# Tile sums of squares on VectorE, a root between two weight splits, and the output set by transposes: an encoder layer on one core

## What was changed

Sum for x: VectorE adds the squares' tiles in two groups of four, as ScalarE finishes each half, into `csum` and into `csum_b` (the first tile of `lru_u`); TensorE then does one matmul with ones on each, into one bank, in place of eight. Twelve small matmuls with no reader go ahead of it. Sum for the memory: VectorE adds its eight tiles after the first norm, and one matmul follows, in place of eight. VectorE makes its constants (`iota_f`, `iota_c`, `roff`, `sel_base`, `job_e`) after the norm of x instead of first. ScalarE splits the first half of the first weights, loads the root's table, takes the root, and splits the second half then. `set_out` transposes with the transpose mode of the matmul; pieces 1 and 2 go between the halves of output chunks 2 and 3 instead of after chunks 2 and 3, and the bias matmul of the logits goes ahead of the last piece.

```diff
--- before.py
+++ after.py
@@ -164,6 +164,7 @@
         ghot = sig[:, 1, T:2 * T].rearrange("p (t n e) -> p t n e", t=TT, n=TOP)
         par = sb("par", [P, KT, N_PAR])
         csum = sb("csum", [P, T])
+        csum_b = lru_u[:, 0, :]
         ident = sb("ident", [P, P])
         ones = sb("ones", [P, P])
         before = sb("before", [P, P])
@@ -507,10 +508,11 @@
                 a.activation(lru_a[:, ks, :], xT[:, ks, :], ACT.Square).then_inc(x_sq, 1)
             a.wait_ge(lam_abs, 1)
             a.activation(lam[:, 2], lam_ps[:, 0], ACT.Exp).then_inc(lam_exp, 1)
-            split_w("cg", 0)
             a.wait_ge(consts, CONSTS)
             a.activation(fin[:, 2:3], ones[:, 0:1], ACT.Sqrt)
+            split_w("cg", 0, (0,))
             root(1, stat("sum_x2"))
+            split_w("cg", 0, (1,))
             split_x(lru_h, h_ready, h1_hi)
             a.wait_ge(mem_in, 16)
             a.activation(lru_u[:], memT, ACT.Square).then_inc(m_sq, 1)
@@ -759,23 +761,13 @@
                     pe.wait_ge(*read[PRODUCTS[n - NBANK]])
                 return bank[n % NBANK]
 
-            def sum_channels(name, src, squared):
-
-                dst = product_bank(name)
-                ready, pieces = squared
-                for k in range(KT):
-                    if k % (KT // pieces) == 0:
-                        pe.wait_ge(ready, k // (KT // pieces) + 1)
-                    last = nc.tensor.matmul(dst[:, 0:T], ones[:], src[:, k, :], start=k == 0, stop=k == KT - 1)
-                last.then_inc(product, 1)
-
             def sum_partitions(name, n):
 
                 pe.wait_ge(summed, n)
                 nc.tensor.matmul(product_bank(name)[:, 0:T], ones[:], csum[:], start=True,
                                  stop=True).then_inc(product, 1)
 
-            def project_parts(name, i, parts, arrives=None, token_major=False):
+            def project_parts(name, i, parts, arrives=None, token_major=False, midway=None):
 
                 dst = product_bank(name, i)
                 n = CHUNK_AT[(name, i)]
@@ -786,6 +778,8 @@
                         pe.wait_ge(w_lo_ready[b], 2 * (n // SPLIT_BUFS) + k // HALF + 1)
                     if arrives:
                         pe.wait_ge(*arrives(k))
+                    if midway and k == HALF:
+                        midway()
                     for m in range(2):
                         cols = slice(m * P, (m + 1) * P)
                         d = dst[:, m * T:(m + 1) * T]
@@ -805,7 +799,14 @@
                               token_major=True)
 
             pe.wait_ge(consts, CONSTS)
-            sum_channels("sum_x2", lru_a, (x_sq, 2))
+            for i in range(12):
+                nc.tensor.matmul(bank_a[:, 0:P], ones[:], ident[:], start=True, stop=True)
+            dst = product_bank("sum_x2")
+            for half in range(2):
+                pe.wait_ge(summed, half + 1)
+                last = nc.tensor.matmul(dst[:, 0:T], ones[:], csum[:] if half == 0 else csum_b, start=half == 0,
+                                        stop=half == 1)
+            last.then_inc(product, 1)
 
             for i in range(12):
                 nc.tensor.matmul(bank_a[:, 0:P], ones[:], ident[:], start=True, stop=True)
@@ -814,7 +815,7 @@
                     project_parts(name, i, h1_parts,
                                   arrives=(lambda k: (h1_done, k + 1)) if (name, i) == ("cg", 0) else None)
                     if (name, i) == ("cg", 0):
-                        sum_channels("sum_m2", lru_u, (m_sq, 1))
+                        sum_partitions("sum_m2", 3)
             for i in range(4):
                 project_parts("k", i, mem_parts, arrives=(lambda k: (mem_done, k + 1)) if i == 0 else None)
 
@@ -835,10 +836,10 @@
             project_parts("ga", 1, h1_parts)
             project_parts("ga", 2, h1_parts)
             lru_gates_of(0, (2, 3))
-            sum_partitions("ln_mean", 1)
+            sum_partitions("ln_mean", 4)
             project_parts("ga", 3, h1_parts)
             project_parts("gb", 0, h1_parts)
-            sum_partitions("ln_var", 2)
+            sum_partitions("ln_var", 5)
             project_parts("gb", 1, h1_parts)
             project_parts("gb", 2, h1_parts)
             lru_gates_of(1, (0,))
@@ -852,7 +853,7 @@
             for i in range(4):
                 project_parts("wo", i, merged_parts, arrives=(lambda k: (mg_done, k // 2 + 1)) if i == 0 else None)
             project_v(1)
-            sum_partitions("sum_x1", 3)
+            sum_partitions("sum_x1", 6)
             project_v(2)
             for i in range(4):
                 project_parts("q", i, h2_parts, arrives=(lambda k: (h2_done, k + 1)) if i == 0 else None)
@@ -897,7 +898,8 @@
                 for k in (2 * i, 2 * i + 1):
                     for t in range(TT):
                         last = nc.tensor.matmul(y_ps[:, t, k * P:(k + 1) * P], xT[:, k, t * P:(t + 1) * P], ident[:],
-                                                start=k % 4 == 0, stop=False, skip_group_check=True)
+                                                start=k % 4 == 0, stop=False, is_transpose=True,
+                                                skip_group_check=True)
                 if i % 2:
                     last.then_inc(y_set, 1)
                 for k in (2 * i, 2 * i + 1):
@@ -908,17 +910,16 @@
                 return last
 
             pe.wait_ge(router_in, 32)
-            for i in range(4):
-                project_parts("o", i, attn_parts, arrives=(lambda k: (at_done, k // 2 + 1)) if i == 0 else None)
-                if i == 1:
-                    logitT_bank = product_bank("logitT")
-                if i >= 1:
-                    set_out(i - 1)
-            set_out(3).then_inc(product, 1)
+            project_parts("o", 0, attn_parts, arrives=lambda k: (at_done, k // 2 + 1))
+            project_parts("o", 1, attn_parts)
+            logitT_bank = product_bank("logitT")
+            set_out(0)
+            project_parts("o", 2, attn_parts, midway=lambda: set_out(1))
+            project_parts("o", 3, attn_parts, midway=lambda: set_out(2))
             dst = product_bank("logit")
-
             nc.tensor.matmul(dst[:, TT * P:TT * P + NE], ones[0:1, :], rb_row[:], start=True,
                              stop=True).then_inc(chunk_used, USED_BASE)
+            set_out(3).then_inc(product, 1)
             pe.wait_ge(logitT_ready, 1)
             for t in range(TT):
                 last = nc.tensor.transpose(dst[:, t * P:(t + 1) * P], lgT[:, t * P:(t + 1) * P], ident[:])
@@ -1094,6 +1095,19 @@
                     if k > 0:
                         lo_part(parts[1], tmp[:, k - 1:k, :], parts[0], slice(k - 1, k), (hi_ready, k), done)
 
+            def sum_tiles(src, ready, n, dst=csum[:]):
+                v.wait_ge(ready, n)
+                nc.vector.reduce_sum(dst, src.rearrange("p k t -> p t k"), AX.X).then_inc(summed, 1)
+
+            sum_tiles(lru_a[:, 0:HALF, :], x_sq, 1)
+            v.wait_ge(par_in, 16)
+            lam_in = par[:, :, P_LAM:P_LAM + 2]
+            nc.vector.scalar_tensor_tensor(lam_ps[:, 0], lam_in, -1.0, lam_in, ALU.mult, ALU.min).then_inc(lam_abs, 1)
+            sum_tiles(lru_a[:, HALF:KT, :], x_sq, 2, csum_b)
+            variance("sum_x2")
+            inverse_root(1, "sum_x2")
+            rms_parts(lru_h, xT, stat("sum_x2"), P_MIX_G, h1_parts, h1_hi, h1_done)
+
             v.wait_ge(consts, CONSTS)
             step(nc.vector.tensor_copy(iota_f[:], iota_i[:]))
             step(nc.vector.tensor_scalar(iota_c[:], iota_f[:], float(CAP), float(CAP), ALU.is_ge, ALU.mult))
@@ -1103,20 +1117,7 @@
             step(nc.vector.tensor_scalar(sel_base[64:P, :], sel_base[64:P, :], -64.0, None, ALU.add))
             for r in range(MAX_ROUNDS):
                 step(nc.vector.tensor_copy(job_e[:, NE * r:NE * (r + 1)], iota_f[:, 0:NE]))
-
-            v.wait_ge(par_in, 16)
-            lam_in = par[:, :, P_LAM:P_LAM + 2]
-            nc.vector.scalar_tensor_tensor(lam_ps[:, 0], lam_in, -1.0, lam_in, ALU.mult, ALU.min).then_inc(lam_abs, 1)
-            for half in range(2):
-                v.wait_ge(x_in[half], 16)
-            variance("sum_x2")
-            inverse_root(1, "sum_x2")
-            rms_parts(lru_h, xT, stat("sum_x2"), P_MIX_G, h1_parts, h1_hi, h1_done)
-
-            def sum_tiles(src, ready, n):
-                v.wait_ge(ready, n)
-                nc.vector.reduce_sum(csum[:], src.rearrange("p k t -> p t k"), AX.X).then_inc(summed, 1)
-
+            sum_tiles(lru_u[:, :, :], m_sq, 1)
             v.wait_ge(lam_exp, 1)
             step(nc.vector.tensor_scalar(lam_ps[:, 1], lam[:, 2], 2.0, None, ALU.add))
             step(nc.vector.reciprocal(lam_ps[:, 1], lam_ps[:, 1]))
```

## The computation

```python
def rms_norm(x, g):
    return x * lax.rsqrt(jnp.mean(x * x, axis=-1, keepdims=True) + NORM_EPS) * g

def reference(x, mem, ...):          # x and mem (1, 256, 1024) f32, one layer
    h = rms_norm(x, norm_mix_g)
    x = x + parallel_mixer(h, w_in, ...)      # RG-LRU branch + Conformer branch, gates, w_out
    h = rms_norm(x, norm_xa_g)
    x = x + memory_cross_attention(h, rms_norm(mem, norm_mem_g), w_q, w_kv, w_o)
    h = rms_norm(x, norm_ffn_g)
    x = x + moe_ffn(h, router_w, router_b, exp_w_up, exp_b_up, exp_w_down, exp_b_down)  # top 4 of 32
    return rms_norm(x, final_norm_g)
```

## Where the time went without the edit

| what | value |
|---|---|
| time, median of 3 runs | 1297.29 us (1297.09 to 1298.1) |
| the profiled execution: its time / its span | 1295.41 us / 1293.7 us |
| PE busy | 1222.5 us (94%) |
| DVE busy | 434.7 us (34%) |
| ACT busy | 344.7 us (27%) |
| POOL busy | 258.5 us (20%) |
| chain that ended last | PE 60%, DMA 25%, DVE 11%, ACT 3% |

### One profiled run, no edit

How to read it: one execution, slowest core, us unless ns; L and a number is a source line. 1 busy time by engine, 2 the same in 40 slices (tenths; PEclk the granted TensorE clock), 3 DMA queues, 4 the chain that set the end, 5 groups by cost and what they waited for, 6 DMA issues and landing times.

```text
span 1293.7 us, 16707 instructions
## 1 busy us (share of the span) xinstructions
PE 1222.5 (94%) x6770; PEld 640.4 (50%) x6770; DVE 434.7 (34%) x904; ACT 344.7 (27%) x522; POOL 258.5 (20%) x121
## 2 busy tenths in 40 slices
PE   7999999989989999999999999999999999999996
PEld 6999999989943333333333333333333333333332
DVE  6999699453432111112111121111111122111112
ACT  6675597446321111111111111111111111111111
POOL 5998676876400000000000000000000000000000
PEclk9999999999999999999999999999999999999999
DMA  6765444774699999999999999999999999999995
GB/s 234 215 197 184 160 152 142 264 241 131 268 386 428 429 403 429 429 427 429 429 428 429 428 428 429 428 429 428 430 428 428 429 429 428 429 430 428 428 430 216
DMA packets 88459, 463.49 MB, mean 358 GB/s; under 512 B 9378, under 2 KB 62754, under 8 KB 63714
## 3 DMA queue, kind: packets, MB, share of 16 engines
q1 hardware_dynamic: 87986, 461.65, 87.7%
q10 hardware_dynamic: 432, 1.26, 0.3%
HBM read 461.84 MB, written 1.05 MB: 358 GB/s over the span
## 4 chain that ended last, share of the span: by engine, by line
PE 60%; DMA 25%; DVE 11%; ACT 3%; issue 1%; SPq 0%; DVEq 0%; ACTq 0%
PE bank L1013 23%; PE bank L799 18%; DMA after_val<-in_exp_w_up 13%; PE bank L1036 12%; DMA ring<-in_exp_w_up 11%; PE y_ps L976 2%; PE bank L1026 1%; DVE sig L1436 1%; DVE sig L1439 1%; DVE sig L1433 1%; DVE sig L1434 1%; ACT lru_a L730 1%; PE bank L956 1%; PE bank L970 1%; DMA ring<-in_w_in 1%
## 5 line engine op out<-in xcount | busy, mean ns | idle before, releaser
L1013 PE MATMUL bank<-ring,lru_a 128*64 128x512 f32 x1248 | 278.0, 595 | 22.8 <-DMA ring<-in_exp_w_up 19.0
L474 POOL TENSOR_TENSOR w_lo<-ring,w_hi 128x1024 fp32r<-128x1024 f32 x104 | 252.7, 2463 | 86.9 <-ACT w_hi L492 63.0
L1013 PEld LDWEIGHTS bank<-ring,lru_a 128*64 128x64 f32 x1248 | 87.6, 137 | 203.9 <-issue 160.8
L1433 DVE TENSOR_SCALAR sig<-bank 128x512 f32<-128x512 f32 x32 | 22.1, 692 | 476.1 <-PE bank L1013 476.1
L799 PE MATMUL bank<-x_hi,w_hi 128*128 128x256 f32 x576 | 162.1, 281 | 6.9 <-DVE mid_lo L1086 3.5
L799 PE MATMUL bank<-x_hi,w_lo 128*128 128x256 f32 x576 | 160.7, 279 | 0.0
L1036 PE MATMUL bank<-ring,lru_a 128*64 128x512 f32 x656 | 145.9, 595 | 0.0
L738 ACT ACTIVATE sg<-sig 128x512 f32<-128x512 f32 x32 | 20.3, 633 | 469.7 <-DVE sig L1433 469.7
L799 PEld LDWEIGHTS bank<-x_hi,w_hi 128*128 128x128 f32 x576 | 108.3, 188 | 9.1 <-issue 3.7
L799 PEld LDWEIGHTS bank<-x_hi,w_lo 128*128 128x128 f32 x576 | 108.0, 188 | 0.1
L799 PE MATMUL bank<-h_lo,w_hi 128*128 128x256 f32 x384 | 107.7, 280 | 0.0
(11 more groups left out here) (266 smaller groups left out, 1463.0 us busy)
## 6 DMA issues: line engine op xcount, KB each, us to landing
ring<-in_exp_w_up SPq DMA_DIRECT2D x78, 2048.0 KB, 31.8
ring<-in_exp_w_down SPq DMA_DIRECT2D x41, 2048.0 KB, 35.2
after_glu<-in_exp_w_up SPq DMA_DIRECT2D x16, 2048.0 KB, 30.6
after_xT<-in_exp_w_up SPq DMA_DIRECT2D x16, 2048.0 KB, 31.7
after_val<-in_exp_w_up SPq DMA_DIRECT2D x16, 2048.0 KB, 33.2
ring<-in_w_in SPq DMA_DIRECT2D x24, 1024.0 KB, 5.2
after_glu<-in_exp_w_down SPq DMA_DIRECT2D x8, 2048.0 KB, 34.9
after_xT<-in_exp_w_down SPq DMA_DIRECT2D x7, 2048.0 KB, 35.3
```

Source lines behind the costliest of these rows:

```text
L474: pool.tensor_tensor(w_lo[n % PRE_SLOTS][:, ks, :], pre_slot[n % PRE_SLOTS][:, ks, :], w_hi(n)[:, ks, :], ALU.subtract).then_inc(w_lo_read ...
L1013: last = nc.tensor.matmul(dst[CAP * half:CAP * (half + 1), :], xg[:, k % 4, CAP * (k // 4):CAP * (k // 4 + 1)], w[:, 2 * F * row + col + 5 ...
L1433: nc.vector.tensor_scalar(gc, bank_g[:], LIMIT, None, ALU.min).then_inc(gclip_ready, 1)
```

## Expected

The opening was taken as bound by a serial chain (squares, sum, root, reciprocal), then TensorE; later, expert weight streaming. Terms 0.6 + 1.9 - 1.05 = 1.45 us slower gave 1298.7 us, range 1296.0 to 1301.8.

## Measured

About level: a run takes 0.42% more time than it did.

The changed kernel takes 1304.09 us (median of 6, 1301.54 to 1306.2) against 1298.72 us for the kernel before (median of 6): ratio 1.0042, 95% interval 1.0031 to 1.0053. It is slower by 5.4 us.

A forecast was written before the change was run, and what follows sets the result against it.

The forecast's parts named there:

- The first chunk starts 0.9 us earlier: Opening, sum for x: with two four-tile reductions the product stands near 11.4 us, so the first chunk starts about 0.9 us earlier.
- The memory's sum stands 0.6 us later: Opening, second sum: VectorE makes constants, then reduces to about 26.7 us; the sum stands near 27.2 against 26.54, 0.6 us later.
- The fourth chunk's weights arrive 1.9 us late: Projections behind the memory's sum: GpSimd delivers the first half near 45.8 us, TensorE wants it near 43.9; 1.9 us more.
- VectorE's lateness dies in its idle time: After the opening: VectorE's own delay is absorbed by its 8.94 us of idle and adds nothing.
- The output gives back 1.05 us: Output: eight 0.89 us matmul instructions become four, transposes take 0.45; pieces and the last chunk's wait give back about 1.05 us.
- The clock: TensorE: colder after 4.8 us of idling; with the late splits, 4 us or more in all.
- the rival: Opening: late splits and colder TensorE after idling cost 4 us or more in all, giving 1300.5 us; slower had chance 0.23.

## Looking back

### Why the prediction had the right sign and the wrong size

It forecast 1298.7 us, that is 1.45 us slower and within 0.2% (upper bound 1301.8). Measured: 1304.09 against 1298.72 us, 5.4 us slower, ratio 1.0042 (1.0031 to 1.0053).

**The main cause is the memory's sum on VectorE.** With only that part of the change the kernel took 1304.33 us, 1.0039 times before (4.9 us more); with only the first sum, the constants and ScalarE's new order around the root 1.0011; with only the output 0.9998. TensorE had summed the memory's squares in 3.72 us, while VectorE went through the small chain of operations on lambda, a parameter of the recurrent branch. Now VectorE reduces for 3.74 us first, and what follows is late at three places. "The stretch" is the 960 matmuls (20 chunks of projections) behind this sum.

- TensorE waits. Ahead of the stretch it stood idle for the sum: 3.5 and 5.0 us in the two traces of the changed kernel, 4.0 us in both traces with only the memory's sum moved.
- Its clock falls in that wait: 0.53 of 2.4 GHz from 28 to 34 us, where before it was 1.00. In the second trace of the changed kernel the 960 matmuls took 114.14 us against 112.31, with no wait among them: 1.8 us for the clock. They began at 28.96 us against 27.76 in the second trace of before. These two add to 3.0 us, all that this pair of traces differs by there (143.10 against 140.07 us); the two executions differ by 3.1 us in all.
- The memory's variance comes 6.9 us later (33.69 against 26.81 us; 5.9 in the second pair), and ScalarE, which takes its work in order, stood 7.62 us idle in front of the memory's root. The splits queued behind it reached GpSimd at 44.32 us. With only the memory's sum moved, TensorE waited 0.6 and 1.0 us for these weights, and the stretch's fourth chunk began at 47.60 and 47.00 us, against 44.6 worked out for the second trace of before (27.76 us and 144 matmuls of 0.117 us). The constants ahead of the same chain do a part of it too: with the memory's sum left on TensorE the variance still came at 31.55 us, and TensorE waited 0.4 us for the weights.

**Two limits, each hidden by the other.** Keeping TensorE busy in its two waits held the clock at 1.00 from 16 to 34 us but gave only 1.0029: the weights of the stretch's third and fourth chunk were late, and TensorE waited 1.5 us for them. With the splits also moved ahead of the memory's root these waits were gone, and the kernel came to 1.0009 (0.9999 to 1.002). So by the ratios 4.3 of the 5.4 us hang on this stretch's clock and queue order, as far as the two beats told of below fell alike in the runs of both. Moving the splits without keeping TensorE busy gave 1.0022, but its trace has no wait that the changed kernel's lack, so this number is not explained by the queue.

Step by step, as the prediction put it:

- *The first chunk starts 0.9 us earlier.* In the first pair of traces it did not (16.59 us against 16.62), in the second it did (16.81 against 17.84). The norm of x started 1.1 us earlier in the first pair (14.00 against 15.09 us). But ScalarE now loads the root's table ahead of the first weights' split and not behind it (at 8.97 us instead of 11.48), so the first half was split from 10.38 us instead of 9.46, and GpSimd's subtraction ended at 16.16 us instead of 15.27. VectorE's first subtraction (two operands in SBUF, beside a GpSimd instruction that reads SBUF) took 1.48 us instead of 0.43 and ended at 16.44, just behind it. The Trainium skill, "SBUF — State Buffer", section "Who interferes with whom", says that such a VectorE instruction contends with GpSimd's reads; the trace agrees. What was gained was lost again where the clock was low in the first chunk: 0.57 from 16 to 20 us with the first sum alone, and the stretch began near 27.5 us there, against 26.54 and 27.76 in the two traces of before. The prediction took eight matmuls (5.1 us) away ahead of the first chunk and did not ask what that does to the clock.
- *The memory's sum stands 0.6 us later.* Too small: the stretch began 2.2 us later in the first pair, 1.2 us later in the second. The reduction was priced well (3.91 against 3.74 us); it began at 23.73 and not 22.7, since VectorE left the norm at 21.4 and not at 20.5, and the matmul behind it took 1.22 us at half clock.
- *The fourth chunk's weights arrive 1.9 us late.* The arrival, 46.7 us (44.32 + 2.42), is near the 45.8 forecast, and the path to it is the right one. But it was added to the rest. In the changed kernel's own traces TensorE never waited for these weights, since the wait for the sum and the half clock had already made TensorE itself as late. The clock's loss and this wait overlap, and the term was worth nothing there.
- *VectorE's lateness dies in its idle time.* Right: 8.80 us of idle are left there, against 8.94.
- *The output gives back 1.05 us.* The pieces shrank as forecast (0.44 us each) and the logits came 0.8 us sooner, in every trace with the new output. Behind the last piece ScalarE's 1.27 us of squares ends the wait now. From the logits on, the time to the first expert job varied by 1.2 to 1.4 us between executions of either kind, with a fall of the clock in it, and alone this part measured 0.9998 (0.9989 to 1.0007). Whether the 0.8 us survive is not shown.
- *The clock* appeared only in the rival, at 4 us or more in all with the late splits, 1300.5 us and 23% for slower.

The failed step is this one: TensorE's idle stretch ahead of the second sum's product was priced as a delay of 0.6 us and not as a delay plus the half-speed matmuls behind it; the clock stood at nothing in the sum. Where the two traces have the same beat, the terms measured 1.2 us for the delay, 1.8 us for the clock, nothing for the late weights, and about nothing from there to the end: 3.1 us, against 0.6, 0, 1.9 and -1.05. The rival had the right mechanism, and its 1300.5 us was still 3.6 us too low.

What stays open are the other 2.3 of the measured 5.4 us. They have the size of a beat. In some executions every chunk matmul starts 0.120 us after the last instead of 0.117, with the granted clock at 1.00. Over the whole stretch that is 2.3 us (114.64 us against 112.31, both at full clock), from the fourth chunk on 1.9 us (816 matmuls in 97.60 us against 95.70). The first trace of the changed kernel had it, the second did not. In this stretch, kernels with a part of the change in the opening had it in 5 of 8 traces, kernels without in 0 of 3. Elsewhere the kernel before has it too: in its second trace, for two thirds of the matmuls from 240 to 278 us. In three of the five, both with only the memory's sum moved and the one with only the first sum, the beat was 0.117 us from 34 to 44 us and turned to 0.120 behind TensorE's wait for the late weights. So such a wait may be what lets the beat change; but with TensorE kept busy there were two such waits and the beat stayed at 0.117. Whether the change makes the slower beat likelier, and so how much of the 5.4 us it is, was not settled.

### What to carry to other kernels

A sum moved off TensorE saves nothing if TensorE then waits for it: it loses the wait, and then the slow matmuls that follow the wait. Before work is moved onto an engine, list what stands behind it in that engine's queue, and who blocks in order on the last of it: here 3.74 us of reduction and the constants ahead of it on VectorE became 6.9 us at the memory's root and 7.62 us of idle on ScalarE. And where two limits act on the same stretch, take the later one and not their sum; repairing one of them shows little until the other is repaired too.

### What the runs showed of the hardware that was not expected

- The beat of back-to-back matmuls of 256 columns has two values, 0.117 and 0.120 us, at the same granted clock, same instructions and same operands. It differs between two executions of one kernel; from 34 to 118 us it changed within a trace only at a break of TensorE's work (at 44.7 to 47.6 us, in three traces) or where other operands follow (114 to 117 us).
- Eight matmuls with ones ahead of the first chunk took 5.09 us in the first trace of before and 6.42 us in the second, and 180 matmuls of the query chunks took 21.46 to 24.02 us over the traces, the granted clock being lower in parts of the longer ones. A microsecond or two per place is drawn anew in each execution.
- Small VectorE operations of 128x16 elements took 0.18 us as a rule; one from SBUF to SBUF (at 32.34 us in the changed kernel) took 0.80 us against 0.18 before. It ended at 33.14 us, just behind the GpSimd subtraction that ran from 30.73 to 33.10 us.
